# One product of a zero matrix instead of three ahead of the first expert stage

### Which function is being tuned?

```python
def hierarchical_moe(h, rg_w, rg_b, re_w, re_b, w_gate, w_up, w_down):
    xt = h.reshape(Bn * S, D)                               # 256 x 1024
    g_logits = (xt @ rg_w + rg_b).astype(F32)
    g_top = jnp.argmax(g_logits, axis=-1)
    e_logits = (xt @ re_w + re_b).astype(F32).reshape(-1, N_GROUPS, EXPERTS_PER_GROUP)
    e_in = jnp.take_along_axis(e_logits, g_top[:, None, None], axis=1)[:, 0]
    e_val, e_loc = lax.top_k(e_in, TOP_K)
    e_w = jax.nn.softmax(e_val, axis=-1) * g_w[:, None]
    ...
def block_ffn(args):                                        # for each expert, on its tokens
    xb = xt[tok]
    hb = jax.nn.silu(xb @ w_gate[e]) * (xb @ w_up[e])
    return (hb @ w_down[e]).astype(F32) * wt[:, None]
```

### What does the change do?

One product of the zero matrix is left, where a loop made three.

```diff
                 route_lists_pe(pe, m1, ev, ps)
-                for _ in range(3):
-                    pe.matmul(ps[:, BD + 1, :], zero[:], iota[:], start=True, stop=True)
+                pe.matmul(ps[:, BD + 1, :], zero[:], iota[:], start=True, stop=True)
                 def p_transposes():
...
                 moe_pe(pe, m1, ev, ps, behind_rounds=p_transposes)
```

### Where does the old version spend its time?

How to read it: one execution, slowest core, us unless ns; L and a number is a source line. 1 busy time by engine, 2 the same in 40 slices (tenths; PEclk the granted TensorE clock), 3 DMA queues, 4 the chain that set the end, 5 groups by cost and what they waited for, 6 DMA issues and landing times.

```text
span 1285.1 us, 21719 instructions
## 1 busy us (share of the span) xinstructions
PE 1148.9 (89%) x7581; PEld 622.0 (48%) x7581; DVE 592.1 (46%) x1664; ACT 229.4 (18%) x490; POOL 31.1 (2%) x172
## 2 busy tenths in 40 slices
PE   6899998995777796999998999998999989979996
PEld 5566655442222446854444446653455544435442
DVE  3555436432111213999775636644344424434442
ACT  2013322110000224101235313110000001000000
POOL 1001100000000000000110001000000000000000
PEclk9898888998777897999999997999999989989998
DMA  9996657899999883354422456699999999999994
GB/s 327 381 350 252 263 184 272 316 403 413 413 413 402 326 293 128 131 197 154 173 90 106 164 206 229 252 372 422 420 419 420 420 420 421 419 421 420 420 420 196
DMA packets 105746, 400.02 MB, mean 311 GB/s; under 512 B 12694, under 2 KB 21400, under 8 KB 76976
## 3 DMA queue, kind: packets, MB, share of 16 engines
q1 hardware_dynamic: 104704, 398.16, 79.0%
q10 hardware_dynamic: 816, 0.52, 0.2%
q0 software_dynamic: 128, 0.03, 0.0%
HBM read 397.60 MB, written 1.07 MB: 310 GB/s over the span
## 4 chain that ended last, share of the span: by engine, by line
PE 48%; DMA 7%; SPq 2%; DVE 2%; ACT 1%; issue 1%; DVEq 0%; ACTq 0%
PE ps L2505 17%; PE ps L530 11%; DMA ring<-in_w_exp_gu 7%; PE ps L563 6%; PE ps L486 5%; PE ps L499 3%; PE ps L2540 3%; SPq L986 1%; PE ps L476 1%; PE ps L2642 1%; SPq L228 1%; PE ps L1140 1%; PE ps L549 0%; DVE big L2303 0%; DVE big L2301 0%
## 5 line engine op out<-in xcount | busy, mean ns | idle before, releaser
L530 PE MATMUL ps<-ring,big 128*32 128x512 f32 x1552 | 268.5, 650 | 46.5 <-DMA ring<-in_w_up 26.5
L530 PE MATMUL ps<-big 128*32 128x512 f32 x576 | 140.2, 685 | 27.0 <-DMA big<-in_w_up 14.4
L530 PEld LDWEIGHTS ps<-ring,big 128*32 128x32 f32 x1552 | 72.7, 119 | 167.7 <-issue 167.7
L2505 PE MATMUL ps<-ring,big 128*128 128x512 f32 x320 | 137.9, 592 | 0.5 <-DVE big L2355 0.5
L486 PEld LDWEIGHTS ps<-big 128*128 128x128 bf16 x1776 | 104.5, 98 | 30.7 <-issue 28.4
L486 PE MATMUL ps<-big 128*128 128x128 bf16 x1776 | 113.6, 219 | 1.4 <-ACT big L337 1.4
L2289 DVE SCALAR_TENSOR_TENSOR big<-big 128x256 f32<-128x256 f32 x240 | 105.7, 481 | 9.3 <-issue 0.4
L563 PE MATMUL ps<-ring,big 128*32 128x512 f32 x624 | 101.8, 595 | 0.0
L2505 PEld LDWEIGHTS ps<-ring,big 128*128 128x128 f32 x320 | 60.6, 190 | 75.9 <-issue 74.9
L563 PE MATMUL ps<-big 128*32 128x512 f32 x448 | 79.9, 595 | 0.0
L499 PE MATMUL ps<-parts,slot_tok 128*128 128x512 f32 x280 | 74.8, 410 | 3.1 <-issue 3.1
(11 more groups left out here) (496 smaller groups left out, 1346.9 us busy)
## 6 DMA issues: line engine op xcount, KB each, us to landing
ring<-in_w_exp_gu SPq DMA_DIRECT2D x86, 1024.0 KB, 24.5
ring<-in_w_exp_down SPq DMA_DIRECT2D x37, 1024.0 KB, 24.2
big<-in_w_exp_gu SPq DMA_DIRECT2D x36, 1024.0 KB, 25.1
ring<-in_w_in SPq DMA_DIRECT2D x15, 2048.0 KB, 8.6
ring<-in_w_ada SPq DMA_DIRECT2D x12, 2048.0 KB, 16.9
big<-in_w_exp_down SPq DMA_DIRECT2D x24, 1024.0 KB, 24.8
ring<-in_w_gate SPq DMA_DIRECT2D x41, 512.0 KB, 12.7
ring<-in_w_up SPq DMA_DIRECT2D x41, 512.0 KB, 15.7
```

The source lines that it names most:

```text
L530: last = pe.matmul(ps[rows, BG, :], m.xsT[:, k, rows], m.gu(gu[half][j], k % HALF), start=(k == 0), stop=(k == KC - 1), skip_group_check=True)
L2505: last = pe.matmul(bank, lhs(k), rhs(k), start=(k == 0 and start), stop=(k == kk - 1))
```

### How fast was the old version?

| what | before |
|---|---|
| median of the timed runs | 1279.97 us |
| the profiled execution: own time, span | 1286.85 us, 1285.1 us |
| PE busy | 1148.9 us (89%) |
| DVE busy | 592.1 us (46%) |
| mean granted TensorE clock, share of full | 0.935 |
| HBM read | 397.60 MB, 310 GB/s over the span |
| L530, 1552 products that read the ring of weights: idle before them | 46.5 us, of it 26.5 us for DMA of in_w_up |

### Did it help?

The edit cost 0.71% of the run time.

With one product the kernel takes 1288.49 us (1287.03 to 1291.28, four runs) against 1279.47 us (1277.54 to 1280.63, four runs) before: ratio 1.0071, 95% interval 1.0041 to 1.01, that is 9.0 us slower (5.2 to 12.8). The profiled executions stand closer together than the medians, 1288.28 us after and 1286.85 us before: the profiled one of after is like its timed runs, the one of before is 7 us over its own median.

The account below looks back on a forecast made before the run. TensorE alone was taken to set the pace around the change, with DMA at full rate afterwards. A 2.0 us gain against clock costs left -1.1 to +1.2 us, so 1280.3 us, no measurable change; range 1278.2 to 1283.4 us.

Parts of the forecast that it names:

- The direct gain of 2.0 us: Ahead of the slots: without two zero products, TensorE starts slots near 218.1 us instead of 220.13 us, 2.0 us earlier.
- The clock against it: Behind the zero products: TensorE may stay at 1.2 GHz through the picks, costing 2.1 us more and spending the gain.
- The three cases held likeliest: Clock returns at the old time (1.1 us gain), after picks (gain spent), or 2.5 us into first round (1.2 us cost).
- the strongest way to the other side: Clock low for the first round's whole first half: 3.5 us of work becomes 7 us, time about 1283.6 us, 0.3% slower.
- The load's delay reaches the end, about one to one: At the next weight load, issued at 228.96 us: what moves this issue should move the end by about as much.

### Why was the prediction wrong?

The forecast was 1280.3 us (1278.2 to 1283.4) and no measurable change; the kernel takes 1288.49 us against 1279.47 us.

**Main cause.** The two products that were taken out cost nothing at full clock, and they kept TensorE's clock up for the work behind them. With three products in an execution in which the clock held, they took 2.84 us and were done 0.70 us before TensorE could go on with the one-hot columns from VectorE. With one product TensorE idles 2.41 us there, the granted clock falls from 1.00 to 0.50 (2.4 to 1.2 GHz) and returns nearly 14 us later. Each of the two picks (the products that gather the token rows) takes 2.7 us instead of 1.52, and the first half of the first round of gate and up products is slowed too. From the first counting product to the next load of weights it is 18.6 us instead of 13.6: 5.0 us, most of it in a stretch in which no DMA moves weights. Three runs point to this wait and the clock in it: with the two products put back but one column wide, 1287.95 us and the same 18.6 us; with two full products, 1279.82 us and 14.8 us; with one product and a longer wait in place of the work, 1285.74 us and 19.5 us. The mean granted clock over the whole execution was 0.933 to 0.935 in all four executions with one product. The low clock in this stretch accounts for 5.0 of the 9.0 us.

**The direct gain of 2.0 us: wrong.** The prediction read the zero products as holding TensorE 2 us longer than the one-hot columns need. They did so only in the traced execution, in which the clock had fallen to half near 214 us, before they began to run, and made them 5.49 us long. At full clock there is nothing to gain. That execution took 1286.85 us, 7 us over the median of the same kernel, and both figures stood in the table of the kernel before. Its mean granted clock was 0.935. Of 21 later executions of that kernel the 16 of up to 1281.37 us had 0.939 to 0.946, and the five of 1282.04 to 1286.36 us had 0.937 to 0.939. So the sum was worked out for a clock that was low for longer than in most of the executions that make the median, and set against that median. The Trainium skill, page "TensorE: Matmul & The Clock Gate", section "Part 1: The HAM clock gate (the "warmup" mystery)", says that the point at which the clock changes is run-variable for one kernel; the traces agree, with a low clock from 214 to 221 us in one execution of the three-product kernel and none in this stage in another.

**The clock against it: right in kind, too small.** The three cases held likeliest had the clock back near its old time, after the picks, or 2.5 us into the first round, for between -1.1 and +1.2 us. It came back about 4 us into the round, between the last of these and the case that was named as the strongest way to the other side, a clock that is low for the whole first half of the round, priced at 1283.6 us. That moved the load by 2.7 us against the traced execution of before (18.6 us against 15.9), and by 5.0 us against one in which the clock held, which at 1279.14 us is the nearer of the two to the median. Even the strongest case, with 3.6 us, was too small against the measured 9.0 us.

**The load's delay reaches the end, about one to one: borne out, within a wide interval.** With nine products, at full clock in picks and round, the load went out 5.8 us later than with three at full clock, counted from the first counting product, and the kernel took 5.1 us more (2.8 to 7.5).

**What stays open.** These 5.0 us lie just under the interval of the change, 5.2 to 12.8 us, and 4 us of the 9.0 are not settled. Set against the execution of three products with a full clock (1277.4 us), the traced one of after (1286.5 us) is 9.1 us longer: 2.1 us before the counting products, where the code is the same and eight traces lie anywhere from 209.3 to 214.0 us; 5.0 us in the stage, from there to the next load of weights; 2.5 us between that load and the product of the last stage of the block (L2016 of before, at 436.78 and 446.41 us); -0.5 us behind it. The 2.1 us are most likely chance: they follow the clock of the part that no edit touched, with a mean of 0.90 over the first 205 us in the two traces that reach this point last and 0.93 in the two that reach it first. The 2.5 us may not be: the stretch behind the load took 211.4 us with three products at full clock and 211.7 us with two and with nine, whose clock was up in the first round, and 212.7 to 215.4 us in the four kernels whose clock was low into the first round, but also 214.3 us in the traced execution of before, whose clock was back by then. TensorE's wait for the gate and up weights in it was 43.4 us with three at full clock and 54.5 us with one product, but also 49.3 us and 49.0 us with two and with nine, so its size does not tell. Whether the low clock of the first round brings this about, or the moments of the clock's later falls, was not told apart.

### What carries over to other kernels?

Work that does nothing may hold the clock: before it is taken out, compare its length at full clock with the wait that it stands in, and look at the clock and at the work right behind. Here such filler had to be wide, and it worked best in the last wait before the dense work: two products there were enough, one was not, and one there with two in earlier waits gave back only a part (1283.35 us). And compare the traced execution's own time with the median of the timed ones first: when it lies several us off, look at the mean granted clock of both: here 0.935 in the traced execution and 0.939 to 0.946 in most of the others.

### What did the runs show of the hardware?

- The clock fell in the wait ahead of the slots (the products of line 476, which find the token of each slot) in all four traces in which TensorE idled there for 2.08 to 3.41 us, though it had been at 1.00 for at least 8 us before; with 0.70 us of idle time it stayed up, and with 1.56 us it fell a little later and was back ahead of the first round.
- Work did not always hold it. In the traced execution of three products it fell near 214 us, and with nine at about 211 us, each time among the small products behind a wait of 1.43 or 1.44 us; five other traces passed the same wait and the same products at full clock. It came back while the zero products ran, inside 220 to 221 us and inside 214 to 215 us.
- It came back late though TensorE was busy: with one product it was at 0.50 from 218 to 230 us, and busy for most of that time (slots, picks, first round).
- Products of one moving column did not stand in for those of 512 (1287.95 us against 1278.74 us for three full ones).
- One product in its place and one in each of two waits ahead of the counting products gave 1283.35 us, against 1279.26 us for the kernel before and 1288.49 us for one product alone: the same number of products gives less when two of them stand earlier.
